# Norm halves handed over by conditioning, an earlier square-root table, and a reordered hand-over around the experts

### What is the reference?

```python
def rmsnorm(x, g):
    y = x * lax.rsqrt(jnp.mean(x * x, axis=-1, keepdims=True) + EPS)
    return y * g

for layer in range(DEPTH):                  # DEPTH = 2
    # shifts, scales and gates: the condition of the sample for the latent tokens,
    # a learned constant condition for the context tokens
    u  = modulate(rmsnorm(h,  norm1_g[layer]), sh1,  sc1)      # latent
    uc = modulate(rmsnorm(hc, norm1_g[layer]), csh1, csc1)     # context
    h = h + g1 * (concat([y_conv, y_mlstm]) @ w_out[layer])
    u2 = modulate(rmsnorm(h, norm2_g[layer]), sh2, sc2)
    h = h + g2 * channel_mixer(layer, u2, ...)                 # SwiGLU, or the experts
    if not last:
        ...                                                    # the same for hc
return rmsnorm(h, final_norm_g)

def moe_swiglu(xf, router, w1, w3, w2):
    logits = xf @ router
    top_v, top_i = lax.top_k(logits, 2)
    gates = softmax(top_v)
    # each expert works on the tokens that chose it; y is weighed by its gate and added back
    ...
```

### What was edited?

`root_table()` computes one root of a constant on ScalarE, so that the root's table is loaded there; it is called ahead of the squares of norms "1 0", "1 1" and "f". In the norms over 512 tokens the semaphores `scaled_ready` and `u_hi_ready` count each set of 256 columns and no longer each tile, and the second tile is scaled behind the first tile's `u_lo` (in "1 0" also behind what `first_chunks(0)` does). Of the four `utok_lo` casts, which all stood behind the routing on VectorE, two stay there and move ahead of the wait for `count`, and two go to ScalarE. The high and low parts of each expert's `y` are handed over by halves of 512 columns, and the last give-back waits for each half by itself. The output goes in four transfers of 256 KB where it went in two of 512 KB.

```diff
@@ -355,6 +355,7 @@
...
         npass = sb("npass", [1, 1], i32)
         std = sb("std", [P, TT])
+        root_of_eps = sb("root_of_eps", [P, 1])
         rstd = sb("rstd", [P, TT])
         with ExitStack() as stack:
@@ -630,11 +631,11 @@
...
             with sp.Else():
                 sp.nop()
-            for half in range(2):
-                sp.wait_ge(result_ready, half + 1)
-                c = slice(4 * half, 4 * half + 4)
+            for part in range(4):
+                sp.wait_ge(result_ready, part + 1)
+                c = slice(2 * part, 2 * part + 2)
                 sp.dma_start(out[:, c, :], result[:, c, :]).then_inc(out_stored, 16)
-            sp.wait_ge(out_stored, 32)
+            sp.wait_ge(out_stored, 64)
 
 
@@ -677,6 +678,10 @@
...
                     act.wait_ge(*t.next(square_used))
                 nc.scalar.activation(square[:, kt % SQUARES, 0:width], h[:, kt, 0:width], ACT.Square).then_inc(square_ready, 1)
+
+            def root_table():
+
+                nc.scalar.activation(root_of_eps[:, :], cols("eps"), ACT.Sqrt)
 
             def norm(tag, width, final=False):
@@ -689,16 +694,16 @@
...
                 which, l = int(which) - 1, int(l)
                 for kt in range(KT):
-                    act.wait_ge(*t.next(scaled_ready))
                     for s, c in sets(width):
-                        last = nc.scalar.activation(u_hi[:, kt, c], scaled[:, kt % 2, c], ACT.Identity,
-                                                    bias=mod_col(l, 3 * which, kt, s))
-                    last.then_inc(u_hi_ready, 1)
+                        act.wait_ge(*t.next(scaled_ready))
+                        nc.scalar.activation(u_hi[:, kt, c], scaled[:, kt % 2, c], ACT.Identity,
+                                             bias=mod_col(l, 3 * which, kt, s)).then_inc(u_hi_ready, 1)
                     if tag == "1 0" and kt in FIRST_SPLITS:
                         split_to(FIRST_SPLITS[kt])
...
 
             split_to(4)
+            root_table()
             act.wait_ge(tokens_loaded, 16)
             for kt in range(KT):
@@ -857,17 +862,19 @@
...
                                 act.wait_ge(*t.read(f"ffn {g} {c} {j}"))
                                 copy(hid_hi[:, c - 1 + j, :], hid0[:, j, :]).then_inc(hid_hi_ready, 1)
+                    root_table()
                     for j in range(2):
                         act.wait_ge(*t.read(f"ffn 2 9 {j}"))
...
             act.wait_ge(*t.next(route_arg))
             nc.scalar.activation(s2[:, 3, :], s2[:, 2, :], ACT.Exp).then_inc(route_exp, 1)
-            for i in range(0, 8, 2):
+            for i in (0, 2, 4, 5, 6, 7):
                 act.wait_ge(*t.full(f"utok {i}"))
                 ps = bank_of(f"utok {i}")
                 half, tt = i // 4, i // 2 % 2
-                copy(utok_hi[:, tt, 512 * half:512 * half + 512], ps[:, :]).then_inc(read_of(f"utok {i}"), 1)
+                copy((utok_hi, utok_lo)[i % 2][:, tt, 512 * half:512 * half + 512], ps[:, :]
+                     ).then_inc(read_of(f"utok {i}"), 1)
             act.wait_ge(npass_ready, 1)
             passes = act.value_load(npass[0:1, 0:1], min_val=1, max_val=2)
@@ -878,7 +885,7 @@
...
                      ).then_inc(read_of(name), 1)
 
-            with t.loop(passes, {**unit_loops("pass", fill_loops("pass")), y_hi_ready: NE}, 1) as i_pass:
+            with t.loop(passes, {**unit_loops("pass", fill_loops("pass")), y_hi_ready: 2 * NE}, 1) as i_pass:
                 for i in (0, 2):
                     gathered(f"gather {i}", i)
@@ -886,7 +893,7 @@
...
                     copy(pickT[:, 2 * i + 1:2 * i + 3, :], ps[:, :].rearrange("p (e n) -> p e n", e=2)
                          ).then_inc(read_of(f"PT {i}"), 1)
-                with t.loop(NE, {**unit_loops("expert", fill_loops("expert")), y_hi_ready: 1}, NE) as e:
+                with t.loop(NE, {**unit_loops("expert", fill_loops("expert")), y_hi_ready: 2}, NE) as e:
                     for j, (m, c, part) in enumerate(EXPERT_UNITS):
                         split(ahead[0] + j)
@@ -911,9 +918,10 @@
...
                                 act.wait_ge(*t.full(f"y {half}"))
                                 ps = bank_of(f"y {half}")
-                                last_ins = copy(y_hi[:, 512 * half:512 * half + 512], ps[:, :], scale=gcol[:, :])
-                            last_ins.then_inc(y_hi_ready, 1)
+                                copy(y_hi[:, 512 * half:512 * half + 512], ps[:, :], scale=gcol[:, :]
+                                     ).then_inc(y_hi_ready, 1)
             t.loops.append((passes - 1, fill_loops("pass")))
+            root_table()
             for kt in range(KT):
                 act.wait_ge(*t.read(f"final back {kt // 2}"))
@@ -1042,7 +1050,7 @@
...
                         last = STT(result[:, kt, :], h[:, kt, 0:width], cols("final_g")[:, kt:kt + 1],
                                    rs[:, 0:width], ALU.mult, ALU.mult)
-                        if kt % 4 == 3:
+                        if kt % 2:
                             last.then_inc(result_ready, 1)
                     return
@@ -1051,21 +1059,22 @@
...
                 def scale(kt):
                     for s, c in sets(width):
-                        last = STT(scaled[:, kt % 2, c], h[:, kt, c], gain[:, l, which, kt, s:s + 1], rs[:, c],
-                                   ALU.mult, ALU.mult)
-                    last.then_inc(scaled_ready, 1)
+                        STT(scaled[:, kt % 2, c], h[:, kt, c], gain[:, l, which, kt, s:s + 1], rs[:, c],
+                            ALU.mult, ALU.mult).then_inc(scaled_ready, 1)
                 scale(0)
-                scale(1)
+                if width < NT:
+                    scale(1)
                 for kt in range(KT):
-                    dve.wait_ge(*t.next(u_hi_ready))
-
                     for s, c in sets(width):
+                        dve.wait_ge(*t.next(u_hi_ready))
                         last = STT(u_lo[:, kt, c], scaled[:, kt % 2, c], mod_col(l, 3 * which, kt, s),
                                    u_hi[:, kt, c].bitcast(f32), ALU.add, ALU.subtract)
                     last.then_inc(u_lo_ready, 1)
-                    dve.wait_ge(*t.next(scaled_ready))
+                    dve.wait_ge(*t.next(scaled_ready, len(sets(width))))
                     if tag == "1 0":
                         first_chunks(kt)
+                    if kt == 0 and width == NT:
+                        scale(1)
                     if kt + 2 < KT:
                         dve.wait_ge(*t.next(u_lo_ready))
@@ -1374,6 +1383,14 @@
...
                 ).then_inc(gates_split, 1)
 
+            def low_tokens(i):
+                dve.wait_ge(*t.full(f"utok {i}"))
+                half, tt = i // 4, i // 2 % 2
+                nc.vector.tensor_copy(utok_lo[:, tt, 512 * half:512 * half + 512], bank_of(f"utok {i}")[:, :]
+                                      ).then_inc(read_of(f"utok {i}"), 1)
+
+            low_tokens(1)
+            low_tokens(3)
             dve.wait_ge(*t.full("count"))
             ps = bank_of("count")
@@ -1385,12 +1402,6 @@
...
             dve.wait_ge(*t.read("count"))
             chain(nc.vector.tensor_scalar(slot_of[:, :, :], sc8[:, 4], -1.0, None, ALU.add))
-            for i in range(1, 8, 2):
-                dve.wait_ge(*t.full(f"utok {i}"))
-                ps = bank_of(f"utok {i}")
-                half, tt = i // 4, i // 2 % 2
-                nc.vector.tensor_copy(utok_lo[:, tt, 512 * half:512 * half + 512], ps[:, :]
-                                      ).then_inc(read_of(f"utok {i}"), 1)
             passes = dve.value_load(npass[0:1, 0:1], min_val=1, max_val=2)
 
@@ -1411,8 +1422,8 @@
...
                     dve.wait_ge(*t.read(f"{which} {i}"))
 
-            per_expert = {dve_chain: 1, y_hi_ready: 1, hT_hi_ready: len(CHUNKS)}
-            per_pass = {y_hi_ready: NE, hT_hi_ready: NE * len(CHUNKS), dve_chain: 1 + NE, pick_ready: 2}
+            per_expert = {dve_chain: 1, y_hi_ready: 2, hT_hi_ready: len(CHUNKS)}
+            per_pass = {y_hi_ready: 2 * NE, hT_hi_ready: NE * len(CHUNKS), dve_chain: 1 + NE, pick_ready: 2}
             with t.loop(passes, {**unit_loops("pass", fill_loops("pass")), **per_pass}, 1):
 
@@ -1460,8 +1471,8 @@
...
                                 gathered(f"next {i}", i)
                         if j == UPE - 1:
-                            dve.wait_ge(*t.next(y_hi_ready))
                             for half in range(2):
+                                dve.wait_ge(*t.next(y_hi_ready))
                                 c_ = slice(512 * half, 512 * half + 512)
                                 dve.wait_ge(*t.full(f"y {half}"))
@@ -1906,14 +1917,13 @@
...
             def give_back(which, e):
 
-                for half in range(2):
-
-                    pe.wait_ge(*(t.free(f"back {2 + half}") if which == "back"
-                                 else t.read(f"y {half}", later_turns=NE - 1)))
                 if which == "back":
```

(3 more changed lines are left out.)

### Where does the old version spend its time?

One profiled execution on the slowest core, in us unless ns is written; L12 is line 12 of the kernel. 1 busy time (PEld: TensorE's weight loads), 2 busy tenths in 40 slices (PEclk: granted clock), 3 DMA queues, 4 the chain that ended last, 5 costly groups with the idle time before them and its releaser, 6 DMA issues.

```text
span 1770.0 us, 25335 instructions
## 1 busy us (share of the span) xinstructions
PE 1690.0 (95%) x8420; PEld 1399.7 (79%) x8420; DVE 1330.3 (75%) x1832; ACT 955.6 (54%) x1240; POOL 41.0 (2%) x35
## 2 busy tenths in 40 slices
PE   5999998899999999899878999999999999999997
PEld 2676887788888888788777888888888888888886
DVE  6764657586667645567566989899898989899897
ACT  5443236342122222442445777787777777787775
POOL 0000000200000000100120000000000000000000
PEclk7999999999999999899987999999999999999998
DMA  7465211255555454253025989999898989999893
GB/s 291 159 208 191 72 49 48 72 191 190 188 193 179 156 165 143 72 179 106 25 72 198 373 334 361 351 324 376 307 393 300 385 327 359 354 325 376 297 398 121
DMA packets 111230, 407.42 MB, mean 230 GB/s; under 512 B 12352, under 2 KB 12352, under 8 KB 111040
## 3 DMA queue, kind: packets, MB, share of 16 engines
q1 hardware_dynamic: 111168, 406.59, 64.3%
HBM read 405.49 MB, written 1.05 MB: 230 GB/s over the span
## 4 chain that ended last, share of the span: by engine, by line
PE 84%; DVE 7%; issue 4%; ACT 3%; DMA 1%; DVEq 0%; POOL 0%; ACTq 0%; SPq 0%; POOLq 0%
PE bank L1481 25%; PE bank L1483 25%; PE bank L1482 24%; DVE wlo L936 3%; PE bank L1902 2%; PE bank L1539 1%; DVE h L1409 1%; PE bank L1990 1%; PE bank L1561 1%; DMA raw<-stream 1%; ACT whi L655 1%; PE bank L1632 1%; PE bank L1766 1%; PE bank L1510 1%; PE bank L1550 1%
## 5 line engine op out<-in xcount | busy, mean ns | idle before, releaser
L655 ACT ACTIVATE whi<-raw 128x1024 fp32r<-128x1024 f32 x472 | 476.7, 1052 | 367.8 <-PE bank L1483 349.7
L936 DVE TENSOR_TENSOR wlo<-raw,whi 128x1024 fp32r<-128x1024 f32 x472 | 556.7, 1220 | 74.1 <-ACT whi L655 69.1
L1481 PE MATMUL bank<-whi,xe_hi 128*128 128x512 f32 (+1 forms) x768 | 291.9, 380 | 3.6 <-DVE wlo L936 3.6
L936 DVE TENSOR_TENSOR wlo<-raw_more,whi 128x1024 fp32r<-128x1024 f32 x240 | 282.3, 1220 | 15.3 <-ACT whi L655 11.2
L1483 PE MATMUL bank<-whi,xe_lo 128*128 128x512 f32 (+1 forms) x768 | 287.5, 374 | 0.0
L1482 PE MATMUL bank<-wlo,xe_hi 128*128 128x512 f32 (+1 forms) x768 | 287.1, 374 | 0.0
L1481 PE MATMUL bank<-u_hi,whi 128*128 128x512 f32 (+1 forms) x672 | 250.9, 373 | 15.1 <-DVE u_lo L1063 5.8
L655 ACT ACTIVATE whi<-raw_more 128x1024 fp32r<-128x1024 f32 x240 | 242.7, 1054 | 23.0 <-PE bank L1483 21.0
L1482 PE MATMUL bank<-u_lo,whi 128*128 128x512 f32 (+1 forms) x672 | 248.3, 370 | 0.0
L1483 PE MATMUL bank<-u_hi,wlo 128*128 128x512 f32 (+1 forms) x672 | 247.9, 369 | 0.0
L1481 PEld LDWEIGHTS bank<-whi,xe_hi 128*128 128x128 f32 x768 | 144.9, 189 | 31.5 <-DVE wlo L936 6.6
(11 more groups left out here) (240 smaller groups left out, 2048.2 us busy)
## 6 DMA issues: line engine op xcount, KB each, us to landing
raw<-stream SPq DMA_DIRECT2D x528, 512.0 KB, 5.8
raw_more<-stream SPq DMA_DIRECT2D x240, 512.0 KB, 5.9
h<-tokens SPq DMA_DIRECT2D x1, 2048.0 KB, 14.1
out<-result SPq DMA_DIRECT2D x2, 512.0 KB, 2.7
par<-params SPq DMA_DIRECT2D x1, 721.5 KB, 4.1
```

Source lines behind the costliest of these rows:

```text
L655: nc.scalar.activation(whi[slot_of_split(n)][:, c], src, ACT.Copy).then_inc(hi_ready, 1)
L936: TTn(wlo[slot_of_split(n)][:, c], raw_half(n, i)[0], whi[slot_of_split(n)][:, c].bitcast(f32), ALU.subtract).then_inc(lo_ready, 1)
L1481: mm(dst, a_hi, b_hi, start=start, stop=False)
```

### What were the times without the change?

| | |
|---|---|
| median of the runs | 1770.72 us (1769.7 to 1771.51, 3 runs) |
| the profiled execution, its own time | 1771.89 us |
| its span in the trace | 1770.0 us |
| PE busy | 1690.0 us (95%) |
| DVE busy | 1330.3 us (75%) |
| ACT busy | 955.6 us (54%) |
| share of PE in the chain that ended last | 84% (DVE 7%, issue 4%, ACT 3%) |
| mean granted TensorE clock | 0.971 of full |

### What happened to the run time?

The kernel now needs 0.51% more time.

The changed kernel takes 1779.22 us in the median of 7 runs (1775.57 to 1781.13), the kernel before 1769.88 us beside it (1769.31 to 1771.69, 7 runs). The ratio is 1.0051, with a 95% interval of 1.0041 to 1.0061: slower by half a per cent. The profiled execution of the changed kernel took 1781.13 us, the longest of its seven, and has a span of 1779.0 us. That of the kernel before, 1771.89 us, lies 2 us above its median as well, so the two traces differ by 9.0 us and the medians by 9.3.

The account below looks back on a forecast made before the run. The prediction took TensorE to bound the kernel nearly everywhere, with ScalarE and VectorE holding it up in the gaps between stages. Terms of 7.5 us gained and 2.0 lost gave 5.5 us, so 1765.3 us, range 1762.7 to 1768.4.

Parts of the forecast that it names:

- at most 0.3 us to gain: Expert loop, y by halves at the other experts: TensorE has other work there, so nothing to 0.3 us gained.
- The way to a slower kernel that was named: First norm loses 4 us through later weight casts; added waits and low clock eat the rest; 1772 us, no chance of its own.
- the table load right ahead of the squares: First norm, near 24.58 us: no idle stretch hides the root's table load, so about 1.1 us lost.
- the second tile's scaling moved behind a wait: First norm: the second tile's 0.85 us scaling moves behind the wait ending at 42.42 us, another 0.9 us lost.
- the hand-over by sets in "2 0": Norm "2 0": handing over by sets brings the first u_lo about 0.7 us earlier.
- the hidden table load: Norm "1 1", at 734 us: ScalarE's idle stretch ahead of the squares hides the root's table load, 1.28 us gained.
- 0.3 for the hand-over: Norm "1 1": VectorE's chain is its own bound, so handing over by sets closes only small gaps, 0.3 us gained.
- The tokens: Before the picks: removing four low token casts (2.48 us) gains 1.7 us, the rest going to reading the pass count.
- y by halves: Last y: 0.72 us of waiting and one cast of 0.71 us saved, together 1.4 us.
- the smaller transfers: Output at the kernel's end: a smaller last transfer may give 0.5 us.

### Why the change made the kernel slower where a gain was forecast

**The main cause.** The change adds a tile of one float32 a partition, for the result of the small root. It takes 32 bytes and moves every tile allocated behind it, among them the operands that TensorE loads in the expert loop. Each matmul of 512 columns there takes 396 ns in the median where it took 392, each expert 100.88 us where it took 99.7, and the loop 8.2 us more from the second expert on. With that unused tile put into the old kernel, and nothing else, the kernel took 1782.92 us against 1770.5. With the whole change and the tile's one column put into a spare place, so that nothing moved, it took 1766.73 against 1770.5. So the moved tiles cost 12.4 us without the change (1782.92 - 1770.5), and the change without them gains 3.8 us. The two sum to a loss of 8.6 us, and the measured one is 9.3. With the operands of one group of the loop's matmuls moved by 32 bytes, those matmuls alone became slow (396 ns for 392, 1774.95 us against 1770.5 for the one group and 1775.03 against 1769.67 for the other).

**The step that failed.** The prediction was a sum over gaps: it held that the change acts only between the stages, and that in the expert loop TensorE's own work stays as it was, with at most 0.3 us to gain. That term was +0.3 us and is -8.2 us, with another 0.95 us in the first expert (102.18 us to its gather against 101.23 with no tile moved). The code of the hand-over itself brought nothing from the first expert's end on: with no tile moved the changed kernel was 2.23 us ahead there and 2.16 us ahead at the last gather. A line that allocates a tile was in the diff, and it was read as free. A loop that is bound by TensorE for 800 us, 796.5 of them busy in the old kernel's profile, turns one per cent in its matmuls into 8 us, more than all gaps together offered. The forecast of 1765.3 us, with a range of 1762.7 to 1768.4, would have held for the change without the moved tiles (1766.73) and missed the change as it is (1779.22). Even there it is in part luck: that trace has 1.5 us lost to a fall of the clock near 850 us and 0.8 us won behind the first gather, and neither was forecast. The way to a slower kernel that was named, a first norm that loses 4 us and ends the run at 1772, is not what happened: that norm lost 2.2 us.

**The first norm: the loss was named and came.** Forecast were 1.1 us from the table load right ahead of the squares and 0.9 from the second tile's scaling moved behind a wait, 2.0 us in all. The reciprocal came 1.07 us later and the first matmul on u_hi 2.19 us later. The load's part is shown: with no tile moved, and the early load left out and the scaling put back in this norm alone, the reciprocal came at 35.44 us and not at 36.56. The size of the rest is not: with no tile moved the same code lost 0.85 us in all, and in five traces of this norm's old code, the kernel before and the four with unused bytes, the first matmul on u_hi stands anywhere from 51.94 to 53.78 us. The granted clock from 30 to 60 us was 0.71 of full in the old kernel, 0.68 in the changed one and 0.76 with no tile moved.

**Norms "2 0" and "1 1".** For the hand-over by sets in "2 0" 0.7 us were forecast. The first u_lo came 0.53 us sooner behind its rstd, and 0.37 us were left behind the norm. In "1 1" 1.28 us for the hidden table load and 0.3 for the hand-over were forecast; it gained 1.65 us. Then 1.6 us were lost again, because the granted clock stood at 1.2 GHz for a part of 847 to 852 us (0.66 of full on the average), where it had been 1.00 before. The same drop is in the trace of the change with no tile moved, so the change kept little of the gain of "1 1" in either; it is also in the old kernel with only xe_hi and xe_lo moved, and in the old kernel with all tiles 64 bytes higher, so it is not tied to the change's own code. What sets it off there was not isolated.

**The tokens.** 1.7 us were forecast and 1.5 measured: the changed kernel was 1.70 us late when the routing began and 0.20 us late at the first gather. The 2.48 us of casts left the path, and 1.11 us to read the pass count came in their place. Another 0.86 us came between the first gather and 960 us, which was not forecast: the granted clock from 939.5 to 960 us averages 0.65 of full and not 0.61. The old kernel with all tiles 64 bytes higher has 0.73 there and gained 1.5 us, so this is not tied to the changed code either.

**The end.** Forecast were 1.4 us for y by halves, 1.28 for the table load and 0.5 for the smaller transfers, 3.2 in all. From the last gather to the end the old kernel took 30.6 us and the changed one 31.1 in its profiled execution; with no tile moved it took 27.35, which is 3.2 less. The gains were there; the clock took most of them back in the profiled execution of the change. The last give-back began 1.77 us behind the last matmul and not 3.01, still at 2.4 GHz; the clock then fell to 1.2 GHz and the 32 sums behind took 6.82 us and not 3.87. With no tile moved the same code ran these sums at 2.4 GHz in 3.96 us, with the same gap of 1.77 us in front. The old code, whose give-back begins 3.01 us behind the last matmul in each of five traces, shows both as well: its sums took 3.87 us in the kernel before and 3.97 with one unused float32, but 6.82 with xe_hi and xe_lo moved and 6.82 with all tiles 64 bytes higher. So the 2.9 us are a matter of where the clock's steps fall in one execution, and neither the shorter gap nor the change's code decides it. The four transfers did next to nothing: from the last norm's first result to the end 6.16 us for 6.29.

**What stays open.** The runs show that the address of the loaded operand within 128 bytes goes with the pace of the matmuls, that the address of the streamed one does too where that was the one that moved, and that a matmul pays for its own operands only. Whether the pattern repeats each 128 bytes or at a longer distance was not tried. They do not show by which part of the chip: the loads keep their 187 to 188 ns, and the matmuls' records are longer. The page "Advanced Engine Details and Errata" of the Trainium skill (Memory Cachelines) gives SBUF lines of 16 bytes, with a penalty for accesses that change lines. All places compared here are multiples of 32 bytes, so that by this rule alone the runs would have tied; the traces have 389, 392 and 396 ns. The 1.1 us that the unused tile cost ahead of the experts, in stages with other tiles, were not taken apart; two traces of the same old code differ by as much there.

### What carries over to other kernels?

A new tile is a change of all addresses behind it: print them before and after, and give a scratch of a few bytes a place at the end or in the padding of another tile. In a loop bound by TensorE, compare the median matmul of the two profiles first, before any wait; 4 ns in 392 cost more here than all the gaps gave. And try the operands of long runs of matmuls, loaded and streamed, on multiples of 128 bytes: the old kernel gained 1.7 us (1767.93 for 1769.67) from 64 unused bytes. Before a microsecond in one trace is put down to an edit, look at the same stretch in a second trace of the same code: here the clock's steps alone moved the last 32 sums from 3.87 to 6.82 us.

### What did the runs show of the hardware?

- The address of the operand that TensorE loads sets the pace of fp32r matmuls of 512 columns: start to start of three, 0.680 us on a multiple of 128 bytes, 0.687 at 64 and 0.700 at 96 (hT).
- The address of the operand that it streams does so too: with the loaded one unmoved, three took 0.680 us with the streamed one on a multiple of 128 bytes and 0.700 at 64 and at 96 (`hid_hi`, `hid_lo`).
- The same code behind the same idle gap can meet either level of TensorE's clock. With 1.77 us idle ahead of the give-back the 32 sums took 6.82 us at 1.2 GHz in one trace and 3.96 us at 2.4 GHz in another; with 3.01 us idle, 6.82 us in two traces, 3.87 and 3.97 us in two others, and 4.42 us in a fifth.
- A load of ScalarE's table takes 1.283 us in all of its rows, and costs nothing where ScalarE is idle (norm "1 1": the root follows the sums without it). By the page "ScalarE: Activation LUTs" of the Trainium skill (What ACT_TABLE_LOAD costs) the load itself is 1283 ns for every set, and the rows agree. The section adds a drain and comes to about 2.66 us for a switch; here the next activation began 1.29 us behind the load's start (24.54 to 25.83 us), and ScalarE's instruction before had ended at 24.52.
- Reading a count from SBUF into registers stood with 1.11 us of issue ahead of VectorE's next instruction, once the casts that had hidden it were gone.
